# Products of the eight sample rows written to PSUM in groups of four quarters, in a two-layer decoder kernel

### What does this kernel compute?

```python
v, o = u[..., 1024:1536], u[..., 1536:2048]          # mLSTM projections, prompt and sample rows alike

# dsa_sample: eight samples, 1024 cached positions in 8 pages of 128, 8 heads of 64
out = sparse_attend(q, pick(k_pool, k), pick(v_pool, v), sel, tpos, rel_bias)
#   p = softmax(logits); out = einsum('bthk,btkhd->bthd', p, vg)

# memory_attend: 256 memory rows for each sample, 4 heads of 128
p = softmax(einsum('bthd,bshd->bhts', qh, mk) * XD ** -0.5)
mem = einsum('bhts,bshd->bthd', p, mv)

# residual_layer
y = concat([tok, mem_out]) @ w_o
x = layer_norm(ALPHA * x + y)
```

### Which lines change?

The product over the eight sample rows in the projections v and o of layer 0, v of layer 1 and the output projection of both layers is taken with the last 32 rows (24 prompt rows and the 8 of the samples). Its eight contraction steps go to four partition groups of one PSUM bank, two steps each; the bank is copied to SBUF, and one more product with a 0/1 matrix sums the four groups and picks the eight rows. The output projection does this part ahead of its prompt tiles.

In the attention of layer 1 a step takes two page positions of four samples instead of eight of one. The products of the four samples go to partition groups 0, 32, 64 and 96; each multiplies 32 columns of weights, all probabilities of the four samples, and DVE adds up four such steps in SBUF, masks what belongs to other samples and heads, and the narrow products come once for four samples. The pages come one by one in that order, in two halves of four pages. The memory values of the samples go to four groups in the same way, two samples to each.

The core of the diff; the other hunks give buffers, semaphores and copies for it:

```diff
-    put("h32", (np.arange(32)[:, None] % 4 == np.arange(4)[None]) * 1.0)
-    put("e32", (np.arange(32)[:, None] // 4 == np.arange(8)[None]) * 1.0)
+    put("h32", (p % 4 == np.arange(4)[None]) * 1.0)
+    put("e32", (p % 32 // 4 == np.arange(8)[None]) * 1.0)
+    put("quad", (p % 32 - 24 == np.arange(8)[None]) * 1.0)
+    put("own4", ((p % 8 == np.arange(8)[None]) & (p // 32 == p % 32 // 8)) * 1.0)
+    put("b4", (p // 32 == np.arange(4)[None]) * 1.0)
+    col = np.arange(32)[None]
+    put("pmk", ((np.arange(8)[:, None] == col // 16 * 4 + col // 4 % 4) & (col // 4 % 4 == col % 4)) * 1.0)
...
-        VV = WS[:, 1].rearrange("p (n j) c -> p n j c", j=2)
+        VV = WS[:, 1].rearrange("p (n b) c -> p n b c", b=4)
...
+
+        def quarter_rows(pe, key, reader, lhs, rhs):
+
+            bank = ring.open(pe, key, reader)
+            for r in range(2):
+                for j in range(4):
+                    k = 4 * r + j
+                    mm_ = T.matmul(bank[32 * j:32 * j + 32, :], lhs[:, k, TT - 32:TT], rhs[:, k, :], start=(r == 0),
+                                   stop=(r == 1))
+            ring.close(mm_)
+
+        def sum_quarters(pe, key, quarters, reader, parts):
+
+            ring.read(pe, quarters)
+            product(pe, key, reader, [(C("quad"), parts)], NB, 512)
...
                 w = chunk(pe, 1, "v")
-                for i in range(NT):
+                quarter_rows(pe, (1, "v", "quarters"), "act", XT, w)
+                for i in range(4):
                     project_rows(pe, 1, "v", w, i, "act")
-                    if i == NT - 1:
-                        mark_chunk(1, "v")
                     yield
+                sum_quarters(pe, (1, "v", 4), (1, "v", "quarters"), "act", QUAD1)
+                mark_chunk(1, "v")
+                yield
...
-            def sample_values(b):
-
-                if b == 0:
+            def sample_values(u):
+
+                g, pair = u // 4, u % 4
+                if u == 0:
                     ring.read(pe, ("psT",))
                     pe.wait_ge(s["pm8"], 1)
-
-                bank = ring.open(pe, ("spv", b), "dve")
-                T.matmul(bank[:8, :], PM8[:, b, :], R1["v"], start=True, stop=False)
-                for qd in range(4):
-                    pe.wait_ge(s["v_in%d" % qd], 32 * (b + 1))
-                    for j in range(2):
-                        mm_ = T.matmul(bank[:8, :], PTS[:, 2 * qd + j, b * 8:b * 8 + 8], VV[:, qd, j, :], start=False,
-                                       stop=(qd == 3 and j == 1))
-                    if qd < 3:
+                bank = ring.open(pe, ("spv", u), "dve")
+                if pair == 0:
+                    T.matmul(bank, PMX[:, g, :], R1["v"], start=True, stop=False, skip_group_check=True)
+                for n in range(2):
+                    pe.wait_ge(s["v_in%d" % n], 64 * (u + 1))
+                    for b in range(4):
+                        mm_ = T.matmul(bank[32 * b:32 * b + 32, :], PTS[:, 2 * pair + n, 32 * g:32 * g + 32], VV[:, n, b, :],
+                                       start=(pair > 0 and n == 0), stop=(n == 1), skip_group_check=True)
+                    if n == 0:
                         mm_.then_inc(s["v_used"], 1)
                 ring.close(mm_)
 
-            def sample_columns(b):
-
-                ring.read(pe, ("spv", b))
-                bank = ring.open(pe, ("spc", b), "act")
+            def sample_columns(g):
+
+                pe.wait_ge(s["own_ready"], g + 1)
+                bank = ring.open(pe, ("spc", g), "act")
                 for c in range(4):
-                    mm_ = T.matmul(bank[:, c:c + 1], OWN[:, b % 2, c * 128:(c + 1) * 128], C("ones", 8)[:, 0:1],
+                    mm_ = T.matmul(bank[:, 4 * c:4 * c + 4], OWN[:, g, c * 128:(c + 1) * 128], C("b4"),
                                    start=True, stop=True)
                 ring.close(mm_)
...
-            for b in range(NB):
-                for j in range(2):
-                    mm_ = T.matmul(bank[:32, :], MPM[:, b, j, :], MV8[:, b, j, :], start=(b == 0 and j == 0),
-                                   stop=(b == NB - 1 and j == 1))
+            for r in range(4):
+                for q in range(4):
+                    b, j = 2 * q + r // 2, r % 2
+                    mm_ = T.matmul(bank[32 * q:32 * q + 32, :], MPM[:, b, j, :], MV8[:, b, j, :], start=(r == 0),
+                                   stop=(r == 3))
...
                     for name in ("v", "o"):
                         w = chunk(pe, 0, name)
-                        for i in range(NT):
+                        quarter_rows(pe, (0, name, "quarters"), "act", XT, w)
+                        for i in range(4):
                             project_rows(pe, 0, name, w, i, "act")
+                        sum_quarters(pe, (0, name, 4), (0, name, "quarters"), "act", QUAD0[name])
                         mark_chunk(0, name)
                 else:
                     pe.wait_ge(s_l1, 16 * 5)
...
+                for half in range(2):
+                    quarter_rows(pe, (l, "y", half, "quarters"), "act", CT, chunk(pe, l, "wo%d" % half))
                 for i in range(NT + 3):
                     if i < NT:
                         t0, n = TILES[i]
                         for half in range(2):
-                            w = chunk(pe, l, "wo%d" % half)
-                            product(pe, (l, "y", half, i), "dve",
-                                    [(CT[:, c, t0:t0 + n], w[:, c, :]) for c in range(KD)], n, 512)
-                            if i == NT - 1:
+                            if i < NT - 1:
+                                w = chunk(pe, l, "wo%d" % half)
+                                product(pe, (l, "y", half, i), "dve",
+                                        [(CT[:, c, t0:t0 + n], w[:, c, :]) for c in range(KD)], n, 512)
+                            else:
+                                sum_quarters(pe, (l, "y", half, i), (l, "y", half, "quarters"), "dve", QUADY[:, half, :])
                                 mark_chunk(l, "wo%d" % half)
...
+                act_copy(act, (1, "v", "quarters"), QUAD1)
...
-            def out_sample(b):
-                act_copy(act, ("spc", b), CT[:, 0:4, SEQ + b], n=4)
+            def out_sample(g):
+                act_copy(act, ("spc", g), CT[:, 0:4, SEQ + 4 * g:SEQ + 4 * g + 4], n=16,
+                         view=lambda v: v.rearrange("p (c b) -> p c b", b=4))
 
...
+                for half in range(2):
+                    act_copy(act, (l, "y", half, "quarters"), QUADY[:, half, :])
...
-                    V.tensor_tensor(PM8, e8, bc(P8, 1, NB), ALU.mult).then_inc(s["pm8"], 1)
+                    V.tensor_tensor(PMX.rearrange("p g (q h) -> p (g q) h", h=8), bc(C("pmk", NB), 2, 8),
+                                    bc(P8, 1, 32), ALU.mult).then_inc(s["pm8"], 1)
                 if n in VALUES_AT:
-                    b = VALUES_AT[n]
-                    if b >= 2:
-                        ring.full(dve, ("spc", b - 2))
-                    bank = ring.full(dve, ("spv", b))
-                    ring.free(V.tensor_tensor(heads(OWN[:, b % 2, :], 8), heads(bank[:8, :], 8),
-                                              bc(C("ident", 8)[:, 0:8], 2, AD), ALU.mult), ("spv", b))
+                    u = VALUES_AT[n]
+                    g = u // 4
+                    bank = ring.full(dve, ("spv", u))
+                    if u % 4 == 0:
+                        ring.free(V.tensor_copy(OWN[:, g, :], bank), ("spv", u))
+                    else:
+                        ring.read(dve, ("spv", u - 1))
+                        ring.free(V.tensor_tensor(OWN[:, g, :], OWN[:, g, :], bank, ALU.add), ("spv", u))
+                    if u % 4 == 3:
+                        ring.read(dve, ("spv", u))
+                        V.tensor_tensor(heads(OWN[:, g, :], 8), heads(OWN[:, g, :], 8), bc(C("own4"), 2, AD),
+                                        ALU.mult).then_inc(s["own_ready"], 1)
...
-            ring.free(V.tensor_tensor(heads(MOWN), heads(bank[:32, :]), bc(C("h32", 32), 2, XD), ALU.mult), ("msv", l))
+            ring.free(V.tensor_tensor(heads(MOWN), heads(bank), bc(C("h32"), 2, XD), ALU.mult), ("msv", l))
...
-            def values(b):
-                for q in range(4):
-                    if b == 0 and q == 0:
+            def values(u):
+                for n in range(2):
+                    if u == 0 and n == 0:
                         sp.wait_ge(ring.filled, chunk_last[chunk_no[(1, "qm")]])
-                    if b >= 1:
-                        if q < 3:
-                            sp.wait_ge(s["v_used"], 3 * (b - 1) + q + 1)
+                    if u >= 1:
+                        if n == 0:
+                            sp.wait_ge(s["v_used"], u)
                         else:
-                            ring.full(sp, ("spv", b - 1))
-                    pages(a["cache_v"], 8 * b + 2 * q, VV[:, q], s["v_in%d" % q])
```

(33 more changed lines are left out.)

### What does the profiler show before the change?

The page is one execution under the profiler, slowest core; times in us unless marked ns, Lnnn a source line. Parts: engine busy times, 40 slices in busy tenths (PEclk is TensorE's granted clock), DMA queues, the critical chain, the costliest instruction groups (busy, mean ns, idle before and its releaser), DMA issues. The chain is left out here.

```text
span 2199.0 us, 17808 instructions
## 1 busy us (share of the span) xinstructions
PE 1851.5 (84%) x5810; PEld 958.5 (44%) x5810; DVE 771.2 (35%) x1527; ACT 323.2 (15%) x676; POOL 290.4 (13%) x354
## 2 busy tenths in 40 slices
PE   7999986983999999839888972999789489999990
PEld 4553753343444444426743441443333444444440
DVE  1320387133111111150744799322713311111116
ACT  1100241010111111120011120211201011111111
POOL 0111120022110011040000360000002211111004
PEclk9989967885899999959866985999689589999995
DMA  6131044005599999443453120344500549999953
GB/s 234 55 115 58 12 152 172 0 39 230 202 367 364 367 367 366 191 164 134 132 172 94 62 92 0 91 129 134 175 1 29 240 165 367 365 370 365 368 214 126
DMA packets 125729, 400.41 MB, mean 182 GB/s; under 512 B 27751, under 2 KB 31911, under 8 KB 101078
## 3 DMA queue, kind: packets, MB, share of 16 engines
q1 hardware_dynamic: 107678, 338.90, 43.5%
q0 software_dynamic: 17984, 60.69, 7.3%
HBM read 348.54 MB, written 51.06 MB: 182 GB/s over the span
## 5 line engine op out<-in xcount | busy, mean ns | idle before, releaser
L484 PE MATMUL psum<-mem 128*128 128x512 f32 (+13 forms) x2142 | 798.4, 528 | 48.3 <-DVE mem L1608 21.1
L484 PEld LDWEIGHTS psum<-mem 128*128 128x128 f32 (+5 forms) x2142 | 378.4, 191 | 418.6 <-issue 336.9
L864 PE MATMUL psum<-mem 128*128 128x512 f32 x1024 | 456.5, 597 | 2.4 <-DVE mem L1828 2.4
L864 PEld LDWEIGHTS psum<-mem 128*128 128x128 f32 x1024 | 190.1, 191 | 223.8 <-issue 223.8
L851 PE MATMUL psum<-mem 128*128 128x512 f32 x512 | 230.4, 592 | 2.3 <-DVE mem L1840 2.3
L1835 DVE TENSOR_TENSOR mem<-mem,psum 128x256 f32<-128x256 f32 x64 | 27.1, 423 | 422.7 <-ACT mem L1270 422.7
L518 PE MATMUL psum<-mem 128*128 128x128 f32 (+11 forms) x370 | 69.0, 321 | 76.5 <-DVE mem L1684 29.8
L851 PEld LDWEIGHTS psum<-mem 128*128 128x128 f32 x512 | 92.0, 190 | 94.9 <-issue 92.2
L1930 POOL TENSOR_TENSOR mem<-mem 128x1024 f32<-128x1024 f32 (+1 forms) x20 | 52.3, 2616 | 570.5 <-ACT mem L1227 570.5
L839 PE MATMUL psum<-mem 128*128 128x128 f32 x528 | 71.6, 280 | 59.1 <-DMA mem<-x,mem 59.1
L839 PEld LDWEIGHTS psum<-mem 128*128 128x128 f32 x528 | 70.5, 194 | 90.2 <-DMA mem<-x,mem 59.4
(11 more groups left out here) (316 smaller groups left out, 1398.0 us busy)
## 6 DMA issues: line engine op xcount, KB each, us to landing
mem<-in_w_exp_gate SPq DMA_DIRECT2D x64, 1024.0 KB, 7.3
mem<-in_w_exp_up SPq DMA_DIRECT2D x64, 1024.0 KB, 9.7
mem<-in_w_exp_down SPq DMA_DIRECT2D x64, 1024.0 KB, 11.9
expert_out<-mem SPq DMA_DIRECT2D x64, 512.0 KB, 12.7
mem<-in_cache_k SPq DMA_DIRECT2D x64, 256.0 KB, 3.0
mem<-in_cache_v SPq DMA_DIRECT2D x64, 256.0 KB, 3.0
mem<-in_w_in_mlstm SPq DMA_DIRECT2D x5, 2048.0 KB, 8.6
mem<-in_w_in_dsa SPq DMA_DIRECT2D x5, 2048.0 KB, 10.3
```

The lines of the kernel that those rows point to most:

```text
L484: mm_ = T.matmul(bank[:rows, at:at + ncol], lhs, rhs, start=(k == 0), stop=(k == len(terms) - 1))
L864: mm_ = T.matmul(psum[:, j % 2, :].rearrange("p (m f) -> p m f", m=2), XET[:, j % 2, k, :], wv[:, k], start=(k == 0), stop=(k == KD - 1))
```

### How fast was the old version?

| | us |
|---|---|
| time, median of three runs | 2198.49 |
| profiled execution: span | 2199.0 |
| PE busy | 1851.5 (84%) |
| DVE busy | 771.2 (35%) |
| ACT busy | 323.2 (15%) |
| POOL busy | 290.4 (13%) |
| HBM traffic | 348.54 MB read, 51.06 MB written, 182 GB/s |

### Faster or slower?

Change in run time: -3.4%.

The changed kernel takes 2120.42 us against 2196.66 before, each the median of four runs (the 2198.49 above is that of three of them): ratio 0.966, 95% interval 0.964 to 0.968. Its profiled execution spans 2118.7 us, 80.3 less than that of before.

A forecast was written before the change was run, and what follows sets the result against it. The prediction took PE to bound the kernel where most of the change acts. It summed 45 us (attention and memory values), 12 (projections) and 12 (fewer small products) to 69 us saved, giving 2130 us, between 2088 and 2172.

The forecast's parts named there:

- no row showed whether quarters overlap: Small products in neighbouring quarters of PE's array: overlap not shown by any row; half taken as the likeliest gain.
- half, because the two instructions of a float32 product must follow each other: Products with 8 or 32 output rows: half, not three quarters, of their time saved; attention and memory values 45 us.
- the pages keep up: Cached value pages in layer-1 attention: about 2 MB each time and their spacing stay, DMA engines 39% busy; no loss counted.
- six of eight new-value products and column sets go, 12 us: Layer-1 attention: six of eight new-value products at 0.95 and six of eight column sets at 0.98 go, saving 12 us.
- the projections give 12 us, and the memory values 16.5: Projections: 42 us become 21, less 5 for sums and 4 for norms, leaving 12; memory values: half of 33.0 us.
- about 4 us are lost where a layer norm comes into the open: Layer norm of the last prompt tile, hidden behind 13.87 us of products before, comes into the open: about 4 us lost.
- the value projection of layer 1 gives and costs nothing: DVE-bound part of layer 1: 7 of the projections' 49.0 us stand there and give nothing.
- with no overlap about 5 us faster: Whole kernel, if quarters do not overlap at all: a saving of about 5 us.
- full overlap: Whole kernel, if quarters overlap fully: a saving of about 99 us, giving 2100 us.
- The rival: quarters that do not overlap and drain the array at each switch, 2218 us: Small products: each switch drains 0.15 us, for 160 products 24 us against a saving of 5; chance of slower 0.05.

### Why the prediction came out right, and which of its steps were wrong

The forecast was 2130 us (2088 to 2172), 69 us of saving; measured were 2120.42 us and 76 us of saving. The direction and the size held, but that the total came so close is in part luck: the overlap was larger than forecast, and late pages that the forecast had put at nothing took most of the excess back.

**The main cause.** Products that write to four different groups of 32 PSUM partitions (quarters) run at the same time. Sixteen instructions, 7.05 us of PE before, take 1.93 us. With all of them sent to partitions 0 to 31, and the copies and sums behind them cut to those rows, the kernel took 2202.65 us, 82 more and no better than the kernel before. The prediction said that no row showed whether quarters overlap, and took it as likeliest that they do. That held. The Trainium skill, TensorE: Matmul & The Clock Gate, Part 3, has small products in different column groups run concurrently and gives 2.38 times for three of them; by the trace here four give 7.05 / 1.93 = 3.65 times, so the trace agrees and goes further.

**Wrong: half, because the two instructions of a float32 product must follow each other.** They do, but the other three quarters do not wait for that. Eight weight loads start together and four matmuls are under way within 30 ns of the first; each quarter works through its own instructions. PE's groups with 8 or 32 output rows fell from 56.4 us (the cached values), 49.0 (the projections) and 33.0 (the memory values) to 16.2, 20.6 and 12.7, a gain of 71%, 58% and 62% and not 50%, and the last two ran at a lower clock for part of the time; at full clock the memory values of one layer took 3.65 us for 32 instructions, where they had taken 16.3 to 16.7 at a mean clock below 1.

**Wrong: the pages keep up.** The prediction said that bytes and spacing stay and that the DMA engines had room. The bytes did stay, about 2 MB for each step of the cached values (sixteen instructions on eight pages). But such a step lasted 7 us before, and its own buffers were refilled while it ran: SP asked for the first page 2.6 us after the step's start (1398.07) and 4.4 before its end. This is SP's timeline of the kernel before, in a window from 1398 to 1425 us:

```profile
1400.68 8.01 SPq L2140 DMA_DIRECT2D mem<-in_cache_v  x8
```

From there to the start of the next step, 1416.14, were 15.5 us. With the change a step that starts at 1374.76 is over by 1376.69, SP begins at 1376.58, and the next step is due 11.0 us after the first, in one place only 7.8 us (measured with pages that are never late). Eight pages still need 8.0 us to be issued and 3 more to land:

```profile
1376.58 8.01 SPq L2207 DMA_DIRECT2D mem<-in_cache_v  x8
```

So PE waited 9.9 us, and the granted clock over the attention fell from 0.89 to 0.85. With the pages loaded for the first step alone the kernel took 2102.93 us, 17.5 less. Inside the attention this was 9.9 us of waits and 6.3 us in which PE did the same work at a lower clock. The rest is of both signs: the memory values and the output projection behind it were 2.7 and 1.7 us shorter at full clock, and the attention began 2.4 us later. With half of the pages issued by POOL beside SP, 2.5 us came off the waits and nothing off the time (2119.98 us): the issues were done in about half the time, but the pages took longer to land (median 3.7 and 4.4 us against 3.0), and PE's clock was 0.82.

So the attention gave what the forecast had for it for the wrong reasons. Forecast: 28 us by half overlap and 12 by fewer small products, 40 in all. Measured: 8 x (7.05 - 1.93) = 41, and 12 for the small products (six of 0.95, and two sets of 0.79 for eight of 0.98), 53 together, of which 39.8 us arrived between the first cached values and the memory values; with the pages loaded once it was 55.8.

**Right: six of eight new-value products and column sets go, 12 us.** With no overlap the attention was still 13.6 us shorter than before.

**Too small: the projections give 12 us, and the memory values 16.5.** The memory values gave 20.3 us for both layers (16.3 to 6.3 and 16.7 to 6.4). The stretches with the projections v and o and with the two output projections gave 7.9, 6.7 and 6.8 us, 21 together, against 12; here too more than half of a group went, 13.92 to 5.34 us for the 32 instructions of an output projection. Part of the 21 is clock: the short stretch at the lower clock with which an output projection begins now falls on the group for the sample rows, and its prompt tiles take 55.3 us instead of 57.0.

**Right: about 4 us are lost where a layer norm comes into the open.** From the end of the last prompt tile's product to the router of layer 1 it was 25.4 us, 13.9 of them the sample tile, and is 15.0 us, 1.7 of them the sums. What is left grew from 11.5 to 13.3, 1.8 us; layer 0 has the same 1.8, so 3.6 us in both.

**Wrong: the value projection of layer 1 gives and costs nothing.** Its group for the sample rows now stands ahead of the first prompt tile, and DVE, which sets the pace there, waits for a product of PE behind it: 12.7 us instead of 10.9, and 17.9 with no overlap. From the experts of layer 0 to the key logits of layer 1 2.3 us were lost, 1.8 of them here.

**Wrong: with no overlap about 5 us faster.** It was 6 us slower than before. The terms of the forecast give 12 - 5 - 4 = 3 and not 5 to begin with (in the same way about 101 and not 99 with full overlap). The small products' saving was there, 13.6 us, but 14.1 us went before the attention: 7.0 in the value projection of layer 1, as just said, and 7.0 by the router of layer 0, where the sums and projection groups that ran partly at a lower clock are the part of it that the trace shows (over the whole kernel 6.8 us of sums, and 56.1 us for the groups that took 49.0).

**The rival: quarters that do not overlap and drain the array at each switch, 2218 us.** The first half of it is refuted above, and so is the second: sixteen instructions that change quarter at every product end after four passes of 0.43 us and 0.2 us, with no room for 0.15 us at each change. The rival also counted 160 products; the rows have 152. The Trainium skill, TensorEngine Tiling (Array Packing), Key Properties, says that a change of tiling mode drains the engine. The two instructions ahead of the first step took 1.05 us where they took 0.95. But they took the same 1.05 us with all products in one quarter, so this is no cost of going from quarter to quarter. Whether it comes from a drain before the first product of 32 rows, or from these two instructions themselves, which now have 128 output rows and not 8, no run here shows.

### What carries over to other kernels?

A product with 8 or 32 output rows takes a full pass of PE (0.43 us for each of its two instructions here), so four independent ones, or four parts of one sum, belong in PSUM partitions 0, 32, 64 and 96; interleave them, or keep runs for one quarter to four instructions (two float32 products). Before trusting the saving, look at what was hidden behind the slow products: loads that refill their buffers had the product's own length as cover and lose it. And price the ends: a sum of quarters costs two instructions and a copy, layer norms that ran beside the old products come forward, and a group that moves ahead of what another engine waits for costs its length there.

### What did the runs show of the hardware?

- PE reaches past waiting instructions into other quarters, as if each quarter had a place for about four: 32 instructions in four runs of eight took 20 passes of 0.43 us, the same number in runs of four, or interleaved, 8. In strict order of starts the runs of eight would have taken 29. The Trainium skill, TensorE: Matmul & The Clock Gate, Part 3, calls the starts of matmuls strictly in program order; neither the runs of eight nor the runs of four, which overlap in full, agree with that, and the measurement decides.
- The same 32 instructions of the memory values took 6.39 us at a granted clock of 0.56, mostly the lower level of 1.2 GHz, and 3.65 us at 1.00, 2.4 GHz, in the kernel that loads pages once. In the 10 us ahead PE was busy 4.7 us in both, at 0.77 and 0.66; what decided the level is open. Before the change the group ran at 0.83 over its 16.7 us, so an early stretch at the lower level weighed less. A short packed group can pass almost wholly at the lower level: here its time differed by 2.7 us between two kernels in which the group itself is the same.
